# Row-halved transposes into two PSUM banks in the expert units of a two-layer mixer and mixture-of-experts block

## The chip, the cores and the metric

The kernel runs on one core of one Trainium2 chip. The metric is the time of one execution in microseconds (us) of device time; the median of several executions stands for a kernel.

## What is computed

Two layers, each a mixer (a gated spatial MLP and a latent attention, merged) and a channel part. The channel part of layer 0 is a dense SwiGLU, that of layer 1 a top-2-of-8 mixture of experts, on which the change bears. Per expert, with the tokens that chose it as rows:

```
hb = jax.nn.silu(xb @ w1[e]) * (xb @ w3[e])      # xb: tokens x 1024, w1, w3: 1024 x 3584
return hb @ w2[e]                                # w2: 3584 x 1024
```

256 tokens choose two experts each; everything is float32.

## The kernel before

**Units.** The expert stage is 56 units, 8 experts by 7 groups of 512 hidden columns. Four experts are "small" (room for 64 tokens) and four "large" (128 tokens); so 28 units are small and 28 large. Their order is written out by hand:

```
SMALL_AT = (0, 1, 2, 3, 4, 5, 6, 9, 11, 14, 16, 19, 21, 24,
            26, 29, 31, 34, 36, 39, 42, 44, 47, 50, 52, 53, 54, 55)
```

**Weights.** Each unit reads six pieces of 1 MiB (two of `w1`, two of `w3`, two of `w2`) through one queue, SyncE's (SP), into a ring of some 20 buffers (`raw` and, later, others; the trace calls some of them `r`). SP issues a transfer as soon as TensorE (PE) and, for a large unit, VectorE (DVE) have done with what its buffer held. For a large unit ScalarE (ACT, L861) and DVE (L1400) split each piece into a high and a low part (`hi`, `lo`), and PE multiplies three times in fp32r (`three`, L2089 to L2091), 512 columns at a time, with the whole array (the trace writes 128\*128: rows by columns of the array in use). A small unit takes the piece as it is, in float32, and uses the array as two halves side by side (`beside`, L2609, 128\*64); each float32 matmul is two records in the trace.

**Order on PE in unit n** (`unit`): the product with `w1` of unit n, then the turn of the hidden rows of unit n - 1 (`unit_turn`, L2650), then in some units the small jobs below, then the product with `w3` of unit n, then the product with `w2` of unit n - 1 (`unit_down`). The turn takes the hidden rows (tokens on the partitions) and transposes them, 128 columns at a time, into PSUM bank 2: four transposes after a large unit, two after a small one, 28 * 4 + 28 * 2 = 168 in all. ACT (L1160 or L1169) and after a large unit also DVE (L1912) copy the result out, and `unit_down` waits for them (`m_h`). The turn of unit 55 stands inside `unit_down` of unit 54.

**What stands around a turn.** In unit n the matmuls ahead of the turn, and those with `w3` behind it, are 128\*64 when n is small and 128\*128 when n is large. The small jobs between the turn and `w3` are 128\*128: the index rows of an expert (`slot_rows`, L2577), the gather of its tokens (`turn_rows`, L2589), and once the transposes of L2700; for expert i they fall in three units from `PREP_AT`. From the two tables follows:

| around the turn | turns of four | turns of two |
|---|---|---|
| 128\*128 ahead and behind | 10 | 18 |
| 128\*64 ahead and behind | 10 | 5 |
| 128\*64 ahead, 128\*128 behind | 8 | 5 |

`slot_rows` (from the fourth expert on), `turn_rows` and L2700 write PSUM bank 3; ACT (`rows_scaled`, L1141) and DVE (`rows`) read it.

Of the kernel before, what the change touches and what calls it, by code (L numbers as in the profile page):

```python
# [23 lines left out]
P = 128  # L24
D = 1024
SEQ = 256
T = SEQ // P
# [22 lines left out]
GRP = 512  # L50
# [18 lines left out]
f32 = mybir.dt.float32  # L69
f32r = mybir.dt.float32r  # L70
i32 = mybir.dt.int32
ALU = mybir.AluOpType
ACT = mybir.ActivationFunctionType
# [140 lines left out]
HALF_CAP = P // 2  # L214
# [66 lines left out]
Y_BANK = (3, 5)  # L281
X_FIRST = (4, 7, 4, 7)
X_BANK = (1, 3)
CQ_BANK, KR_BANK, V_BANK, U_BANK = (0, 5), (1, 6), (2, 3), (4, 7)
FG_BANK, FU_BANK = (0, 1), (2, 7)
R_BANK = (0, 5)
# [10 lines left out]
def build(nc, A, out):  # L297
    with ExitStack() as ctx:
# [15 lines left out]
        x = sb("x_tok", [P, T, D])  # L314
        r2 = raw[:, NRAW, :]
        r3 = sb("r3", [P, T * D])
        r4 = sb("r4", [P, 4 * 512])
# [16 lines left out]
        ident = sb("ident", [P, P])  # L334
# [111 lines left out]

        def x_small(i):
            return b_whole[SMALL_ITEMS.index(i) % 2][:, :, P:P + HALF_CAP]

        def hT_small(n):  # L450
            return b_whole[0][:, 6:8, 0:P] if n == UNITS_ALL - 1 else b_whole[0][:, 4:6, 0:P]
# [383 lines left out]
        def _(act):  # L835
# [292 lines left out]
            def rows_scaled(i, h):  # L1128

                p, small = PREP_OF[i], i in SMALL_ITEMS  # L1130
                act.wait_ge(m_gath, 2 * p + h + 1)
                owner = {6: 0, 7: 5}.get(i)
                if owner is not None:
                    act.wait_ge(used, NW + last_up_chunk(owner) + 1)
                elif small:
                    wait_emptied(act, LAST_IN[HIDDEN_AT])
                if not small and i > 1:
                    act.wait_ge(m_x, 2 * (i - 1))
                for kk in range(4):
                    k = 4 * h + kk  # L1140
                    m = act.activation(x_small(i)[:, k, :] if small else x_staged[:, k, :],  # L1141
                                       ps[:, 3, kk * P:kk * P + (HALF_CAP if small else P)], ACT.Identity,
                                       scale=AB[:, 3, 0, k:k + 1], bias=AB[:, 3, 1, k:k + 1])
                m.then_inc(m_xf, 1)

# [11 lines left out]
            def hidden_hi(n):  # L1157

                act.wait_ge(m_t, n + 1)
                act.activation(bTh[:, 0:4, 0:P], ps[:, 2, :].rearrange("p (c s) -> p c s", c=4), ACT.Copy).then_inc(m_hh, 1)  # L1160

            def small_silu(n):

# [2 lines left out]
            def small_turned(n):  # L1166

                act.wait_ge(m_t, n + 1)
                act.activation(hT_small(n), ps[:, 2, 0:GRP // 2].rearrange("p (c s) -> p c s", c=2), ACT.Copy).then_inc(m_h, 1)  # L1169

            def weighted_y(i):

# [13 lines left out]
            def unit(n):  # L1186
                i, g = UNITS[n]
                b = max(6 * n - 2, 0)
                if n:
                    moe_hi(b + 2)  # L1190
                else:
                    moe_hi(3, 4)
                if n in FINISH_AT:
                    weighted_y(FINISH_AT[n])
                if n:
                    moe_hi(b + 3)
                    moe_hi(b + 4)
                    (small_turned if SMALL[n - 1] else hidden_hi)(n - 1)
                    moe_hi(b + 5)
                after = b + 6 if n else 4  # L1200
                up_done(n, "w1")
                if SMALL[n]:
                    small_silu(n)
                else:
                    act.activation(h_large, ps[:, 0, :], ACT.Silu).then_inc(m_silu, 1)
                if (i, g) == (END, 3):
                    act.wait_ge(m_gt, 1)
                    act.activation(r4[:, 512:512 + SEQ], ps[:, 3, 0:SEQ], ACT.Copy).then_inc(m_gtc, 1)
                if n in TURN_AT:
                    rows_scaled(*TURN_AT[n])  # L1210
                moe_hi(after if n else 5)
                if n in TURN_AT and TURN_AT[n][0] in LARGE_ITEMS:
                    rows_hi(*TURN_AT[n])
                if n == UNITS_ALL - 1:
                    small_turned(n)
                if n:
                    moe_hi(after + 1)
# [76 lines left out]
        def _(dve):  # L1294
# [571 lines left out]
            def rows(i):  # L1866

                p = PREP_OF[i]
                bank = 4 if p < 3 else 3
                dve.wait_ge(idx_full, p + 1)  # L1870
                dve.tensor_copy(held[:, i, :], ps[:, bank, 0:4]).then_inc(v_rows, 1)
                dve.wait_ge(v_rows, 2 * p + 1)
                dve.scalar_tensor_tensor(srow[:, :], held[:, i, 1:2], ndump[:, :], held[:, i, 0:1], ALU.mult, ALU.add).then_inc(v_rows, 1)
                dve.wait_ge(v_rows, 2 * p + 2)
                if i in SMALL_ITEMS:
                    dve.tensor_scalar(half_row[:, :], srow[:, :], dump[:, :], held[:, i, 3:4], ALU.add, ALU.add).then_inc(half_ready, 1)
                    dve.wait_ge(half_ready, SMALL_ITEMS.index(i) + 1)
                    dve.tensor_scalar(yidx[:, i:i + 1], half_row[:, :], 2.0, upper[:, :], ALU.mult, ALU.add).then_inc(idx_ready, 1)
                else:
                    dve.tensor_scalar(yidx[:, i:i + 1], srow[:, :], dump[:, :], held[:, i, 3:4], ALU.add, ALU.add).then_inc(idx_ready, 1)  # L1880
# [27 lines left out]
            def hidden_lo(n):  # L1908
                dve.wait_ge(m_hh, N_LARGE[n + 1])
                if N_LARGE[n] == 0:  # L1910
                    wait_emptied(dve, LAST_IN[HIDDEN_AT])
                dve.tensor_tensor(bTl[:, 0:4, 0:P], ps[:, 2, :].rearrange("p (c s) -> p c s", c=4),  # L1912
                                  bTh[:, 0:4, 0:P].bitcast(f32), ALU.subtract).then_inc(m_h, 1)

            def small_hidden(n):
                dve.wait_ge(m_silu, n + 1)
# [169 lines left out]
        def _(pe):  # L2086
# [479 lines left out]
            def slot_rows(i):  # L2566

                p = PREP_OF[i]
                if p == 0:
                    pe.wait_ge(first_hot, 1)  # L2570
                else:
                    pe.wait_ge(m_pos, p + 1)
                    pe.wait_ge(idx_ready, p)
                if p >= 3:
                    pe.wait_ge(m_xf, 2 * p - 2)
                for t in range(T):
                    m = pe.matmul(ps[:, 4 if p < 3 else 3, 0:4], r4[:, 512 + t * P:512 + (t + 1) * P], vals[:, t, :], start=(t == 0), stop=(t == T - 1))  # L2577
                m.then_inc(idx_full, 1)

            def turn_rows(i, h):  # L2580

                p = PREP_OF[i]
                pe.wait_ge(idx_ready, p + 1)
                pe.wait_ge(m_xf, 2 * p - 2 + h)
                width = HALF_CAP if i in SMALL_ITEMS else P
                for kk in range(4):
                    k = 4 * h + kk
                    for t in range(T):
                        m = pe.matmul(ps[:, 3, kk * P:kk * P + width], x[:, t, k * P:(k + 1) * P], r4[:, t * P:t * P + width],  # L2589
                                      start=(t == 0), stop=(t == T - 1))  # L2590
                m.then_inc(m_gath, 1)

# [49 lines left out]
            def unit_turn(n):  # L2642

                if SMALL[n]:
                    pe.wait_ge(m_sm, N_SMALL[n + 1])
                else:
                    pe.wait_ge(m_hb, N_LARGE[n + 1])
                src = h_small if SMALL[n] else h_large
                for c in range(2 if SMALL[n] else 4):
                    m = pe.transpose(ps[:, 2, c * P:(c + 1) * P], src[:, c * P:(c + 1) * P], ident[:, :])  # L2650
                m.then_inc(m_t, 1)

            def unit_down(n, turn_next=False):
# [30 lines left out]
            def unit(n):  # L2684
                i, g = UNITS[n]
                if n:
                    pe.wait_ge(m_silu, n)
                unit_up(n, "w1")
                if n:
                    unit_turn(n - 1)  # L2690
                if n == 1:
                    slot_rows(0)
                if n in ROWS_AT:
                    slot_rows(ROWS_AT[n])
                if n in TURN_AT:
                    turn_rows(*TURN_AT[n])
                if (i, g) == (END, 3):
                    pe.wait_ge(m_xf, 2 * EXPERTS - 2)
                    for t in range(T):
                        m = pe.transpose(ps[:, 3, t * P:(t + 1) * P], r4[:, 256 + t * P:256 + (t + 1) * P], ident[:, :])  # L2700
                    m.then_inc(m_gt, 1)
                unit_up(n, "w3")
                if n == 1:
                    pe.wait_ge(ov_ready, 1)
                if n:
                    unit_down(n - 1, turn_next=n == UNITS_ALL - 1)
# [178 lines left out]
```

## Time and profile before

| what | value |
|---|---|
| median of three runs | 1386.73 us (1386.1 to 1387.78) |
| the profiled execution | 1386.74 us |
| its span, first to last instruction | 1385.0 us |
| PE busy | 1363.1 us, 98% of the span |
| DVE, ACT busy | 899.6 us, 672.2 us |
| expert stage | from about 560 us on |
| bytes moved by DMA | 500.56 MB, mean 361 GB/s |

The span lies inside the time of the profiled execution; 1.7 us lie around it. PE's busy time counts matmuls whose ends are modelled and which overlap, so that a stretch with no idle time can still hold short pauses of the array; the starts of the matmuls show these.

### The profile page before, as it was taken

The page shows a single profiled execution, that of the slowest core. Times are in us where ns is not written, and L with a number is a line of the kernel's source. Part 1 is how long each engine was busy: PE and PEld are TensorE (multiplying, and loading weights), DVE is VectorE, ACT ScalarE, POOL GpSimd, SP SyncE. Part 2 cuts the span into 40 slices and gives each one's busy share as a digit, 9 for nine tenths or more (in the row PEclk, how much of TensorE's full clock was granted, in tenths as well). Part 3 has the DMA queues.
Part 4 walks back from the last instruction along what each step waited for, and adds up shares of the span by engine and source line. Part 5 has one row for each costly group of instructions (what it writes and reads, how often), then busy time and mean ns, then how long its engine had stood idle before and what let it go on. Part 6 is the DMA issues. An engine that isn't in the chain of part 4 may idle for free.

```text
span 1385.0 us, 18463 instructions
## 1 busy us (share of the span) xinstructions
PE 1363.1 (98%) x7396; PEld 1034.6 (75%) x7396; DVE 899.6 (65%) x1087; ACT 672.2 (49%) x773; POOL 54.3 (4%) x125
## 2 busy tenths in 40 slices
PE   9999999999999999999999999999999999999995
PEld 6788879878789888557777677777677777777762
DVE  6899979978778765116566575657574665668513
ACT  2773563533468444026365554555463645546311
POOL 6000000000000000100000000000000000000020
PEclk9999999999999999999999999999999999999998
DMA  9948849989554579999999999999999999999995
GB/s 367 418 178 329 327 143 394 397 325 360 187 209 152 226 284 414 368 396 420 421 421 410 422 422 421 419 406 422 421 420 407 420 397 411 423 421 421 420 421 218
DMA packets 72862, 500.56 MB, mean 361 GB/s; under 512 B 8512, under 2 KB 8640, under 8 KB 15298
## 3 DMA queue, kind: packets, MB, share of 16 engines
q1 hardware_dynamic: 69986, 490.91, 87.7%
q0 software_dynamic: 2784, 8.41, 1.6%
q8 instruction: 60, 0.98, 0.3%
q14 instruction: 32, 0.26, 0.1%
HBM read 496.12 MB, written 4.21 MB: 361 GB/s over the span
## 4 chain that ended last, share of the span: by engine, by line
PE 95%; DVE 2%; DMA 2%; ACT 1%; issue 0%; POOL 0%; DVEq 0%; ACTq 0%; POOLq 0%
PE ps L2089 21%; PE ps L2091 21%; PE ps L2090 21%; PE ps L2609 20%; PE ps L2151 2%; PE ps L2589 2%; PE ps L2650 2%; DMA raw<-in_moe_w_dram 2%; PE ps L2315 1%; PE ps L2298 1%; DVE lo L1372 0%; ACT hi L844 0%; PE ps L2305 0%; PE ps L2452 0%; PE ps L2159 0%
## 5 line engine op out<-in xcount | busy, mean ns | idle before, releaser
L1400 DVE TENSOR_TENSOR lo<-raw,hi 128x2048 fp32r<-128x2048 f32 x138 | 311.4, 2287 | 86.6 <-ACT hi L861 86.5
L2089 PE MATMUL ps<-hi,hT_hi 128*128 128x512 f32 (+3 forms) x912 | 355.2, 390 | 3.0 <-DVE hT_lo L1426 1.9
L2091 PE MATMUL ps<-hi,hT_lo 128*128 128x512 f32 (+3 forms) x912 | 349.0, 383 | 0.0
L2090 PE MATMUL ps<-lo,hT_hi 128*128 128x512 f32 (+2 forms) x844 | 322.2, 382 | 0.0
L861 ACT ACTIVATE hi<-raw 128x2048 fp32r<-128x2048 f32 x138 | 257.3, 1915 | 3.7 <-DMA raw<-in_moe_w_dram 3.7
L2089 PEld LDWEIGHTS ps<-hi,hT_hi 128*128 128x128 f32 x912 | 171.3, 188 | 45.7 <-issue 12.5
L2091 PEld LDWEIGHTS ps<-hi,hT_lo 128*128 128x128 f32 x912 | 171.2, 188 | 32.7
L1372 DVE TENSOR_TENSOR lo<-raw,hi 128x2048 fp32r<-128x2048 f32 (+3 forms) x82 | 174.5, 2143 | 26.8 <-ACT hi L844 25.5
L2090 PEld LDWEIGHTS ps<-lo,hT_hi 128*128 128x128 f32 x844 | 158.7, 188 | 27.5
L2089 PE MATMUL ps<-hi,bT_hi 128*128 128x512 f32 (+2 forms) x416 | 163.9, 394 | 0.0
L2609 PE MATMUL ps<-raw,bT_first 128*64 128x256 f32 (+1 forms) x1048 | 159.3, 453 | 4.3 <-DMA raw<-in_moe_w_dram 4.3
L2091 PE MATMUL ps<-hi,bT_lo 128*128 128x512 f32 (+2 forms) x416 | 160.9, 387 | 0.0
L844 ACT ACTIVATE hi<-raw 128x2048 fp32r<-128x2048 f32 (+3 forms) x82 | 144.7, 1798 | 22.6 <-DMA raw<-in_w_fu_dram 15.4
L2090 PE MATMUL ps<-lo,bT_hi 128*128 128x512 f32 (+1 forms) x356 | 137.4, 386 | 0.0
L2609 PEld LDWEIGHTS ps<-raw,bT_first 128*64 128x64 f32 x1048 | 72.2, 137 | 75.9 <-issue 49.5
L1160 ACT ACTIVATE bT_hi<-ps 128x512 fp32r<-128x512 f32 x28 | 16.7, 598 | 194.3 <-PE ps L2650 194.3
L1169 ACT ACTIVATE bT_first<-ps 128x256 f32<-128x256 f32 x28 | 10.7, 384 | 176.8 <-PE ps L2650 176.8
L2089 PEld LDWEIGHTS ps<-hi,bT_hi 128*128 128x128 f32 (+1 forms) x416 | 78.1, 188 | 24.2 <-issue 9.1
L1313 DVE SCALAR_TENSOR_TENSOR raw<-raw,c_rows 128x1024 f32<-128x1024 f32 x80 | 94.6, 1220 | 0.1
L2609 PE MATMUL ps<-raw,bT_second 128*64 128x256 f32 x800 | 92.2, 382 | 0.0
L2091 PEld LDWEIGHTS ps<-hi,bT_lo 128*128 128x128 f32 (+1 forms) x416 | 78.1, 188 | 15.5
L2609 PEld LDWEIGHTS ps<-raw,bT_second 128*64 128x64 f32 x800 | 55.6, 137 | 33.1 <-issue 8.1
(369 smaller groups left out, 1263.4 us busy)
## 6 DMA issues: line engine op xcount, KB each, us to landing
raw<-in_moe_w_dram SPq DMA_DIRECT2D x275, 1024.0 KB, 9.3
r<-in_moe_w_dram SPq DMA_DIRECT2D x52, 1024.0 KB, 9.5
raw<-in_w_ada_dram SPq DMA_DIRECT2D x40, 1024.0 KB, 7.0
raw<-in_w_fd_dram SPq DMA_DIRECT2D x11, 1024.0 KB, 7.4
raw<-in_w_ga_dram SPq DMA_DIRECT2D x8, 1024.0 KB, 5.8
raw<-in_w_gb_dram SPq DMA_DIRECT2D x8, 1024.0 KB, 5.8
raw<-in_w_ab_dram SPq DMA_DIRECT2D x8, 1024.0 KB, 6.0
raw<-in_w_fg_dram SPq DMA_DIRECT2D x8, 1024.0 KB, 7.5
```

The costliest lines, as they stand in the source:

```text
L844: act.activation(high_of(s, e), raw_of(r, e), ACT.Copy).then_inc(hi_done, 1)
L861: act.activation(high_of(s), raw_of(r), ACT.Copy).then_inc(hi_done, 1)
L1313: m = dve.scalar_tensor_tensor(w, w, 1.0, cbc[:, :], ALU.mult, ALU.mult, accum_out=av[:, k:k + 1])
L1372: dve.tensor_tensor(low_of(r, e), raw_of(r, e), high_of(s, e).bitcast(f32), ALU.subtract).then_inc(raw_done, 1)
L1400: dve.tensor_tensor(low_of(r), raw_of(r), high_of(s).bitcast(f32), ALU.subtract).then_inc(raw_done, 1)
L2089: pe.matmul(o, wh, mh, start=first, stop=False)
L2090: pe.matmul(o, wh, ml, start=False, stop=False)
L2091: return pe.matmul(o, wl, mh, start=False, stop=last)
L2151: m = pe.matmul(ps[:, banks[t], 0:width], h0[:, k, t * P:(t + 1) * P], w[:, at:at + width], start=(k == 0), stop=(k == K - 1))
L2589: m = pe.matmul(ps[:, 3, kk * P:kk * P + width], x[:, t, k * P:(k + 1) * P], r4[:, t * P:t * P + width], start=(t == 0), stop=(t == T - 1))
L2609: m = pe.matmul(ps[q * HALF_CAP:(q + 1) * HALF_CAP, bank, 0:width], stationary, w[:, at + q * width:at + (q + 1) * width], start=first, st ...
L2650: m = pe.transpose(ps[:, 2, c * P:(c + 1) * P], src[:, c * P:(c + 1) * P], ident[:, :])
```

## The change

Each transpose of the turn becomes two, one for tokens 0 to 63 and one for tokens 64 to 127. Each reads 64 partitions and streams 64 columns of the identity; the first writes bank 2 and the second bank 3. ACT and DVE read both banks with one instruction, as before in number and in elements, through a pattern that takes 64 values from the one bank and 64 from the other by turns. The jobs that used bank 3 use bank 7, which nothing else uses in this stage until the last scatter.

```diff
+TURN_BANK = (2, 3)
+PREP_BANK = 7
...
+        def halves_turned(n):
+
+            return ps[:, TURN_BANK[0]:TURN_BANK[1] + 1, 0:n * HALF_CAP].rearrange("p h (c s) -> p c h s", c=n)
+
+        def by_half(a):
+            return a.rearrange("p c (h s) -> p c h s", h=2)
...
-                act.activation(bTh[:, 0:4, 0:P], ps[:, 2, :].rearrange("p (c s) -> p c s", c=4), ACT.Copy).then_inc(m_hh, 1)
+                act.activation(by_half(bTh[:, 0:4, 0:P]), halves_turned(4), ACT.Copy).then_inc(m_hh, 1)
...
-                act.activation(hT_small(n), ps[:, 2, 0:GRP // 2].rearrange("p (c s) -> p c s", c=2), ACT.Copy).then_inc(m_h, 1)
+                act.activation(by_half(hT_small(n)), halves_turned(2), ACT.Copy).then_inc(m_h, 1)
...
-                dve.tensor_tensor(bTl[:, 0:4, 0:P], ps[:, 2, :].rearrange("p (c s) -> p c s", c=4),
-                                  bTh[:, 0:4, 0:P].bitcast(f32), ALU.subtract).then_inc(m_h, 1)
+                dve.tensor_tensor(by_half(bTl[:, 0:4, 0:P]), halves_turned(4), by_half(bTh[:, 0:4, 0:P].bitcast(f32)),
+                                  ALU.subtract).then_inc(m_h, 1)
...
-                        m = pe.matmul(ps[:, 3, kk * P:kk * P + width], x[:, t, k * P:(k + 1) * P], r4[:, t * P:t * P + width],
+                        m = pe.matmul(ps[:, PREP_BANK, kk * P:kk * P + width], x[:, t, k * P:(k + 1) * P], r4[:, t * P:t * P + width],
...
                 for c in range(2 if SMALL[n] else 4):
-                    m = pe.transpose(ps[:, 2, c * P:(c + 1) * P], src[:, c * P:(c + 1) * P], ident[:, :])
+                    for h in range(2):
+                        at = slice(h * HALF_CAP, (h + 1) * HALF_CAP)
+                        m = pe.transpose(ps[:, TURN_BANK[h], c * HALF_CAP:(c + 1) * HALF_CAP], src[at, c * P:(c + 1) * P], ident[at, at])
                 m.then_inc(m_t, 1)
```

On PE, in a large unit (unit 18, the turn of large unit 17), before; a row's name gives what is written, then the moving and the stationary operand:

```order
2891 L2091 MATMUL ps<-hi,hT_lo 128x512
2892 L2650 MATMUL ps<-ident,r 128x128 [waits m_hb]
2893 L2650 MATMUL ps<-ident,r 128x128 x3
2894 L2089 MATMUL ps<-hi,hT_hi 128x512 [waits raw_done]
2895 L2090 MATMUL ps<-lo,hT_hi 128x512
```

and with the change (its lines stand 9 to 11 further down):

```order
2891 L2100 MATMUL ps<-hi,hT_lo 128x512
2892 L2661 MATMUL ps<-ident,r 128x64 [waits m_hb]
2893 L2661 MATMUL ps<-ident,r 128x64 x7
2894 L2098 MATMUL ps<-hi,hT_hi 128x512 [waits raw_done]
2895 L2099 MATMUL ps<-lo,hT_hi 128x512
```

Nothing has moved: eight transposes of 64 columns stand where four of 128 stood, with the same waits. The same holds in a small unit (the turn of large unit 38 in unit 39), before:

```order
4131 L2609 MATMUL ps<-raw,bT_first 64x256 x7
4132 L2650 MATMUL ps<-ident,r 128x128 [waits m_hb]
4133 L2650 MATMUL ps<-ident,r 128x128 x3
4134 L2609 MATMUL ps<-raw,bT_first 64x256 [waits raw_full0]
4135 L2609 MATMUL ps<-raw,bT_first 64x256 x7
```

and with the change:

```order
4131 L2618 MATMUL ps<-raw,bT_first 64x256 x7
4132 L2661 MATMUL ps<-ident,r 128x64 [waits m_hb]
4133 L2661 MATMUL ps<-ident,r 128x64 x7
4134 L2618 MATMUL ps<-raw,bT_first 64x256 [waits raw_full0]
4135 L2618 MATMUL ps<-raw,bT_first 64x256 x7
```

Here the row-halved transposes stand between matmuls of the 128\*64 form. On ACT, DVE, GpSimd and SP the order of instructions and waits is the same before and after.

## Rows read from the trace of the kernel before

**Rows 1.** The page: TensorE's granted clock, in tenths, in 40 slices.
```profile
PEclk9999999999999999999999999999999999999998
```

**Rows 2.** Stretches: us, busy time of each engine (records), clock, DMA share, GB/s.
```profile
610.00:910.00 300.00, 300.00 (x1679) 218.32 (x1678) 182.53 (x146) 156.49 (x141) 2.11 (x2) 1.00 1.01 420
910.00:930.00 20.00, 20.00 (x134) 14.12 (x134) 6.07 (x6) 9.06 (x15) 0.99 (x1) 1.00 1.00 392
1040.00:1060.00 20.00, 20.00 (x123) 14.68 (x122) 10.54 (x8) 9.39 (x7) 0.00 (x0) 1.00 0.99 397
1110.00:1130.00 20.00, 20.00 (x128) 15.44 (x128) 8.53 (x7) 8.95 (x11) 0.00 (x0) 1.00 0.98 379
1165.00:1175.00 10.00, 10.00 (x73) 6.89 (x73) 2.89 (x2) 4.94 (x4) 0.97 (x1) 1.00 0.99 387
1180.00:1360.00 180.00, 178.37 (x1028) 124.11 (x1028) 94.65 (x100) 73.99 (x63) 9.61 (x9) 1.00 1.01 421
```

**Rows 3.** Waits from 600 us: who waited for whom: us, times, longest.
```profile
PE ps L2609 <- DMA raw<-in_moe_w_dram: 4.3, 4, 1.6
...
SPq L622 <- PE ps L2091: 413.4, 167, 4.4
```

**Rows 4.** DMA issues from 1110 to 1130 us: count, size, median us to landing.
```profile
raw<-in_moe_w_dram SPq DMA_DIRECT2D x6, 1024.0 KB, 6.5
```

**Rows 5.** DMA issues from 1200 to 1350 us, the same columns.
```profile
raw<-in_moe_w_dram SPq DMA_DIRECT2D x53, 1024.0 KB, 11.2
```

**Rows 6.** The chain that ended last, near the end: start, us, what.
```profile
1347.40 21.25 DMA raw<-in_moe_w_dram
```

**Rows 7.** All matmul records of L2650: duration in ns, least, median, most.
```profile
L2650 PE MATMUL ps<-ident,r x168: 270/272/330, 562.6 to 1361.9; 128*128 128x128 f32 x168
```

**Rows 8.** PE around a turn of four in a large unit: start, us.
```profile
957.45 0.39 PE L2091 MATMUL ps<-hi,hT_lo 128*128 128x512 f32 x1
957.68 0.60 PE L2650 MATMUL ps<-ident,r 128*128 128x128 f32 x4
...
958.35 0.40 PE L2090 MATMUL ps<-lo,hT_hi 128*128 128x512 f32 x1
```

**Rows 9.** The copy-outs behind that turn, on ACT and DVE.
```profile
958.31 0.60 ACT L1160 ACTIVATE bT_hi<-ps 128x512 fp32r<-128x512 f32 x1 [5.28 <-PE ps L2650]
958.95 0.69 DVE L1912 TENSOR_TENSOR bT_lo<-ps,bT_hi 128x512 fp32r<-128x512 f32 x1 [0.75 <-ACT bT_hi L1160]
```

**Rows 10.** PE around a turn of two in a large unit.
```profile
1142.05 0.39 PE L2091 MATMUL ps<-hi,hT_lo 128*128 128x512 f32 x1
...
1142.73 0.39 PE L2090 MATMUL ps<-lo,hT_hi 128*128 128x512 f32 x1
```

**Rows 11.** PE around a turn of four in a small unit.
```profile
1126.11 1.03 PE L2609 MATMUL ps<-r,bT_first 128*64 128x256 f32 x8
1127.07 0.66 PE L2650 MATMUL ps<-ident,r 128*128 128x128 f32 x4
1127.66 1.30 PE L2609 MATMUL ps<-raw,bT_first 128*64 128x256 f32 x10
```

**Rows 12.** PE at a turn with a gather of tokens behind it.
```profile
848.62 0.66 PE L2650 MATMUL ps<-ident,r 128*128 128x128 f32 x4
849.11 0.67 PE L2589 MATMUL ps<-r,x_tok 128*128 128x64 f32 x5
```

**Rows 13.** PE in the dense layer, where 64 rows follow 128 and back.
```profile
286.19 0.39 PE L2091 MATMUL ps<-hi,bT_lo 128*128 128x512 f32 x1
...
286.84 0.39 PE L2090 MATMUL ps<-lo,bT_hi 64*128 64x512 f32 x1
287.08 0.39 PE L2091 MATMUL ps<-hi,bT_lo 64*128 64x512 f32 x1
...
287.73 0.39 PE L2090 MATMUL ps<-lo,bT_hi 128*128 128x512 f32 x1
```

**Rows 14.** PE in the last scatter, four float32 products on alternate row halves.
```profile
1371.49 1.99 PE L2783 MATMUL ps<-r 64*128 64x512 f32 x8 [0.85 <-ACT r L1256]
```

More of the change, by code:

```diff
@@ L1141, in rows_scaled @@
                     m = act.activation(x_small(i)[:, k, :] if small else x_staged[:, k, :],
-                                       ps[:, 3, kk * P:kk * P + (HALF_CAP if small else P)], ACT.Identity,
+                                       ps[:, PREP_BANK, kk * P:kk * P + (HALF_CAP if small else P)], ACT.Identity,
                                        scale=AB[:, 3, 0, k:k + 1], bias=AB[:, 3, 1, k:k + 1])
@@ L1207, in unit @@
                     act.wait_ge(m_gt, 1)
-                    act.activation(r4[:, 512:512 + SEQ], ps[:, 3, 0:SEQ], ACT.Copy).then_inc(m_gtc, 1)
+                    act.activation(r4[:, 512:512 + SEQ], ps[:, PREP_BANK, 0:SEQ], ACT.Copy).then_inc(m_gtc, 1)
                 if n in TURN_AT:
@@ L1868, in rows @@
                 p = PREP_OF[i]
-                bank = 4 if p < 3 else 3
+                bank = 4 if p < 3 else PREP_BANK
                 dve.wait_ge(idx_full, p + 1)
@@ L2576, in slot_rows @@
                 for t in range(T):
-                    m = pe.matmul(ps[:, 4 if p < 3 else 3, 0:4], r4[:, 512 + t * P:512 + (t + 1) * P], vals[:, t, :], start=(t == 0), stop=(t == T - 1))
+                    m = pe.matmul(ps[:, 4 if p < 3 else PREP_BANK, 0:4], r4[:, 512 + t * P:512 + (t + 1) * P], vals[:, t, :], start=(t == 0), stop=(t == T - 1))
                 m.then_inc(idx_full, 1)
@@ L2699, in unit @@
                     for t in range(T):
-                        m = pe.transpose(ps[:, 3, t * P:(t + 1) * P], r4[:, 256 + t * P:256 + (t + 1) * P], ident[:, :])
+                        m = pe.transpose(ps[:, PREP_BANK, t * P:(t + 1) * P], r4[:, 256 + t * P:256 + (t + 1) * P], ident[:, :])
                     m.then_inc(m_gt, 1)
```

## The prediction

> **What bounds the kernel now.** I read the stretches of the expert stage first, since the page's 98% for PE does not say whether PE or the weight stream sets the pace. In the stretches [rows 2] both look full: PE has no idle time from 610 to 1175 us, and the DMA engines' share is 1.01 at 420 or 421 GB/s. The clock is granted in full, 2.4 GHz [rows 1, 2], and I expect no change of it. The waits [rows 3] say that PE waited for data four times, 4.3 us in all, and the chain [rows 6] puts these at the end: the last piece was issued at 1347.40 and landed 21.25 us later. So the end is set by the arrival of the last weights, not by PE. But SP waited for PE in 167 of its transfers behind a large unit's matmuls alone [rows 3], because a buffer has to be given back first. What that is worth is seen where the rate falls: from 1110 to 1130 us the DMA engines moved 379 GB/s, from 1165 to 1175 us 387 GB/s, and from 1180 to 1360 us 421 GB/s without a break [rows 2]. In the first of these a piece landed 6.5 us after its issue [rows 4], behind 1180 us 11.2 us [rows 5]. A piece of 1 MiB takes 1.049 MB / 421 GB/s = 2.49 us to move, so the queue was about two pieces shorter at the dips than later. There the stream lacked issues: it missed (1 - 379/421) \* 20 = 2.0 us and (1 - 387/421) \* 10 = 0.8 us. Behind 1180 us it is a closed train, and the train ends when it ends because of when it started.
>
> From this follows a rule for the sum. What PE gains or loses up to about 1170 us moves the issues up to there, and with them the train and the end. What it gains or loses later falls into a queue of 11.2 us and is not seen, as long as PE is not more than its 4.3 us late at the end.
>
> **The change part by part.** *The edits of ACT and DVE* have the same elements and number. The copy-outs of a turn [rows 9] end at 959.64 us, when PE has still to do the rest of the 24 matmuls with `w3` that it began at about 957.68 + 0.44 = 958.12 us: 24 \* 0.23 = 5.5 us, to 963.6 us. The reading by turns from two banks costs something between nothing and a doubling of 0.60 + 0.69 us, and either lies under this cover of 4.0 us; cost nothing. If that cover were gone, each turn would cost PE up to 1.3 us. *The other bank* for gathers adds no wait: bank 7 is free in this stage, and the waits are unchanged. Cost nothing. It removes no wait on the path either, since PE has none there [rows 3].
>
> *The transposes.* All else is PE's own time in 56 turns. What I need are four prices.
>
> The stream of one transpose of 128 columns: records of 0.272 us [rows 7], four of them in 0.60 us, so they start (0.60 - 0.272) / 3 = 0.109 us apart [rows 8].
>
> The regular distance from one matmul of 512 columns to what follows it is 957.68 - 957.45 = 0.23 us [rows 8].
>
> A turn in a large unit costs little more than its streams: four, from the matmul ahead to the second behind, 958.35 - 957.45 = 0.90 us, less two regular distances = 0.44 us [rows 8]; two, 1142.73 - 1142.05 = 0.68, less 0.46 = 0.22 us [rows 10].
>
> The price of a change of form of the array. In the dense layer, where a product of 64 rows follows one of 128, the matmul ahead and the second behind stand 286.84 - 286.19 = 0.65 us apart, and on the way back 287.73 - 287.08 = 0.65 us, against 0.46 us without a change: 0.19 us each [rows 13]. On the way from 128\*64 to a transpose it is less: the last pair of L2609 ends its stream at 1126.11 + 4 \* 0.214 = 1126.97 us (eight records of 256 columns go in four pairs), the transposes' record begins at 1127.07, and four of them take 0.66 us, which is 0.06 us more than in rows 8, the weight load that was not made ahead [rows 11]. So: 0.10 us of emptying plus 0.06 us of load = 0.16 us into a turn. Where no change follows, none is paid: from the first transpose to the first gather matmul it is 849.11 - 848.62 = 0.49 = 0.06 + 4 \* 0.109 us [rows 12].
>
> The Trainium skill, TensorEngine Tiling (Array Packing), Key Properties, says that changing the tiling mode, and not merely the tile, drains the engine. That is the rule against this change, and rows 13 agree with it, at 0.19 us a time. The same page of the skill, Theoretical Speedup, gives up to twice the speed for a contraction of at most 64; by that alone the sum would be the fastest of the rivals below.
>
> The new transposes' own time is shown by no row. Bounds for one couple of halves: below, 0.054 us, half of 0.109 for half the columns, both halves at once; above, 0.12 us, one behind the other at the 0.06 us of a load. That products on the two row halves, to two banks, run at once is seen in the last scatter: eight records of 512 columns in 1.99 us, the last of them 0.59 long, so starts over 1.40 us [rows 14]; one stream of 512 columns is 0.43 us (twice the 0.214 of 256), and one behind the other they would start over 7 \* 0.43 = 3.0 us. I take the pairs, and since a load of 0.06 us is longer than a stream of 0.054 us, 0.06 us a couple.
>
> Now the turns by their surroundings, counted in the section on the kernel:
>
> - 128\*128 on both sides: two changes of form are new. Four: 0.16 + 4 \* 0.06 + 0.19 = 0.59 against 0.44, +0.15 us; two: 0.16 + 0.12 + 0.19 = 0.47 against 0.22, +0.25 us. 10 \* 0.15 + 18 \* 0.25 = +6.0 us.
> - 128\*64 on both sides: both changes are paid already [rows 11], only the streams shorten by 0.049 us each: -0.20 and -0.10 us. -10 \* 0.20 - 5 \* 0.10 = -2.5 us.
> - 128\*64 ahead, 128\*128 behind: one change is new. 0.19 - 0.20 = -0.01 us for the eight fours, 0.19 - 0.10 = +0.09 us for the five twos: +0.4 us.
>
> Sum +3.9 us of PE. Up to 1172 us fall 8 and 14 of the first kind (+4.7), 6 and 1 of the second (-1.3), and seven fours and all five twos of the third (+0.4): +3.8 us. Of these the queue at the dips can take a little, since a dip is a thin queue and no empty one; I take 0.4 us, so the end moves by +3.4 us. The profiled execution took 1386.74 us, which is the median of the runs; 1386.74 + 3.4 = **1390.1 us**.
>
> **The rivals.** *No overlap of the halves.* If the couple takes 0.109 us or more (two transposes behind each other), the sum has 168 \* 0.049 = 8.2 us more, PE +12.1 us, the end about +11 us: 1397.7 us. For it: no transpose on half the rows is in the trace. Against it: rows 14. Chance 0.12.
>
> *The stream hides it.* If the dips are not for want of issues (small packets of other queues lie there too), the stream of 421 GB/s is the bound throughout, PE's 3.9 us fit into its 4.3 us of waits [rows 3], and the time stays within 1 us: 1387 us. For it: the share is 0.98 or more even in the dips [rows 2]. Against it: the shorter landing times there [rows 4, 5]. Chance 0.14.
>
> *Faster: the turn pays no new change of form.* If weights for one half can be loaded while the other works, or the transposes' own form needs no emptying, then the 28 \* (0.16 + 0.19) + 13 \* 0.19 = 12.3 us of new changes fall away, and PE has -8.4 us. The end follows by what the stream can win back: it missed 2.8 us in these two dips and (1 - 392/421) \* 20 = 1.4 us and (1 - 397/421) \* 20 = 1.1 us in the two before [rows 2], 5.3 us, and lesser ones besides, so -4 to -8 us, 1381 us in the middle. It decides from the point where a change costs less by 3.9 / 12.3, so where a third of the price in rows 13 falls away. For it: half of the 0.19 us is a load that a transpose does faster, which the 0.16 us counts only on the way in. Against it: rows 13 show it in both directions and in the very form, 64\*128. Chance 0.14.
>
> **How the numbers follow.** My forecast has 0.58, with a range of its own of 1388.5 to 1392 us (0.055 to 0.07 us a couple, a change at 0.15 to 0.19 us, 0 to 1.5 us taken by the queue). 0.02 is left for what I have not thought of. The range of 8 in 10 takes in the forecast, the hidden case and the missing overlap, and leaves out the faster one: 1385.5 to 1398 us. A measurement tells 0.2%, or 2.8 us, from no change. Of the forecast's 0.58, about 0.40 lies above +2.8 us and 0.18 below it. Slower: 0.40 + 0.12 + 0.01 = 0.53. Same: 0.18 + 0.14 + 0.01 = 0.33. Faster: 0.14.
>
> **What the changed profile would show.** The turn's records with 64 columns in couples that start a few to some 40 ns apart, with the next couple about 0.06 us later; if they stand evenly 0.05 or 0.06 us apart each, the halves do not overlap. In a large unit, from the matmul ahead of a turn of four to the second behind it 1.05 us instead of 0.90, and 0.93 instead of 0.68 for two; if these are 0.70 and 0.58, no change of form was paid. In a small unit the 1127.07 to 1127.66 us of [rows 11] shortened from 0.59 to 0.39 us. PE's waits for data still only at the end, and shorter there, down from 4.3 us, if the stream took PE's lateness; unchanged or so if it was carried on to the stream. At the dips a lower rate than 379 GB/s and landing times under 6.5 us. The prediction is wrong if the turns are priced rightly and the end has still not moved: then the dips were no want of issues. It is wrong the other way if ACT or DVE, reading two banks by turns, become so slow that PE waits for `m_h` ahead of `unit_down`.

## The result, and the profile after

| kernel | median of its runs, us | least to most | ratio to before, 95% interval |
|---|---|---|---|
| before | 1386.64 | 1385.78 to 1388.07 | |
| changed | 1390.34 | 1389.61 to 1390.81 | 1.0027 (1.002 to 1.0035) |

The changed kernel is 3.7 us slower. Its profiled execution took 1390.04 us with a span of 1388.3 us, against 1386.74 and 1385.0 us, so 3.3 us more of both; the numbers below are from these two executions.

All records of the turn in the changed kernel (L2661 is what was L2650), with the least, median and most ns of one, answer to [rows 7]:

```profile
L2661 PEld LDWEIGHTS ps<-ident,r x336: 134/138/140, 562.6 to 1364.8; 64*128 64x128 f32 x168
L2661 PE MATMUL ps<-ident,r x336: 222/223/275, 562.6 to 1364.9; 64*128 64x64 f32 x168
```

A record is 0.049 us shorter than before (0.272 to 0.223), and there are 336 of them instead of 168. The array is used as 64\*128. Around the turn of four in a large unit that [rows 8] show, PE now has (start, us):

```profile
960.10 0.39 PE L2100 MATMUL ps<-hi,hT_lo 128*128 128x512 f32 x1
960.42 0.46 PE L2661 MATMUL ps<-ident,r 64*128 64x64 f32 x8
960.81 0.50 PE L2098 MATMUL ps<-hi,hT_hi 128*128 128x512 f32 x1
961.15 0.40 PE L2099 MATMUL ps<-lo,hT_hi 128*128 128x512 f32 x1
```

From the matmul ahead to the second behind it are 1.05 us instead of 0.90. The eight transposes themselves are faster, 0.46 us for the group instead of 0.60; but they begin 0.32 us behind the start of the matmul ahead instead of 0.23, and the second matmul behind comes later still. The view merges the eight; in windows that end just behind the start of the first, the second and the third couple it gives, one window a row:

```profile
960.42 0.28 PE L2661 MATMUL ps<-ident,r 64*128 64x64 f32 x2
960.42 0.34 PE L2661 MATMUL ps<-ident,r 64*128 64x64 f32 x4
960.42 0.40 PE L2661 MATMUL ps<-ident,r 64*128 64x64 f32 x6
```

The first two records are 0.27 us long each and together span 0.28 us, so the two halves of a couple start within some 0.01 us of each other. Each later record is 0.22 us long, so the second couple starts 0.34 - 0.22 = 0.12 us behind the first, and from there on a couple adds 0.06 us. Around a turn of two, which answers to [rows 10]:

```profile
1145.63 0.39 PE L2100 MATMUL ps<-hi,hT_lo 128*128 128x512 f32 x1
1145.95 0.34 PE L2661 MATMUL ps<-ident,r 64*128 64x64 f32 x4
...
1146.55 0.39 PE L2099 MATMUL ps<-lo,hT_hi 128*128 128x512 f32 x1
```

0.92 us instead of 0.68. And in a small unit, which answers to [rows 11]:

```profile
1130.81 0.46 PE L2661 MATMUL ps<-ident,r 64*128 64x64 f32 x8
1131.20 1.08 PE L2618 MATMUL ps<-raw,bT_first 128*64 128x256 f32 x8
```

0.39 us from the start of the turn to the group behind it, instead of 0.59: here the change gains. The copy-outs that [rows 9] show have kept their lengths though they now read two banks by turns:

```profile
960.92 0.60 ACT L1169 ACTIVATE bT_hi<-ps 128x512 fp32r<-128x512 f32 x1 [5.43 <-PE ps L2661]
961.55 0.69 DVE L1921 TENSOR_TENSOR bT_lo<-ps,bT_hi 128x512 fp32r<-128x512 f32 x1 [0.71 <-ACT bT_hi L1169]
```

How late PE is along the way is read from the same turn in both kernels. The first turn begins at 562.56 us before and 562.58 us after. Turn 41 begins at 1172.28 us before, and in the changed kernel here:

```profile
1176.25 0.46 PE L2661 MATMUL ps<-ident,r 64*128 64x64 f32 x8
```

So PE lost 3.9 to 4.0 us up to there. The stretches, which answer to [rows 2], show what became of it (the columns are those of that group; the first two rows span the whole time up to 1180 us, of the kernel before and then of the changed one, the others are the changed kernel's):

```profile
610.00:1180.00 570.00, 570.00 (x3164) 416.94 (x3163) 347.42 (x265) 302.70 (x273) 8.17 (x7) 1.00 1.01 416
```

```profile
610.00:1180.00 570.00, 570.00 (x3269) 411.24 (x3268) 343.59 (x263) 298.82 (x271) 8.16 (x7) 1.00 1.01 414
...
910.00:930.00 20.00, 20.00 (x129) 14.09 (x128) 6.69 (x6) 6.86 (x11) 0.99 (x1) 1.00 0.97 379
...
1110.00:1130.00 20.00, 20.00 (x116) 15.91 (x116) 11.41 (x8) 7.04 (x10) 0.00 (x0) 1.00 0.98 382
1165.00:1175.00 10.00, 10.00 (x57) 7.67 (x57) 2.05 (x2) 2.25 (x2) 0.36 (x1) 1.00 1.01 416
1180.00:1360.00 180.00, 180.00 (x1062) 124.65 (x1060) 97.97 (x101) 77.85 (x65) 9.63 (x9) 1.00 1.01 421
```

Up to 1180 us the stream moved 414 GB/s instead of 416; over 570 us that is 570 \* 2/416 = 2.7 us of transfer less (the rates are rounded to 1 GB/s, so 1.4 us more or less). Behind it the rate is 421 GB/s in both. The end of the chain and PE's waits for data answer to [rows 6] and [rows 3]:

```profile
1351.80 20.16 DMA raw<-in_moe_w_dram
```

```profile
PE ps L2618 <- DMA raw<-in_moe_w_dram: 3.5, 4, 1.5
```

The last piece was issued 4.4 us later (1351.80 against 1347.40) and landed 3.3 us later (1371.96 against 1368.65), and PE's waits for data shrank by 0.8 us, to 3.5 us. The landing alone accounts for the whole 3.3 us of the span.

### The profile page after: what moved, and what is told of

It is laid out like the page before. It is cut to its first block, busy times and chain, and to the rows that moved or that the text cites. A ratio compares the mean times of both kernels' runs of the same rounds, so it can differ in the third digit from the quotient of the medians.

```text
span 1388.3 us, 18799 instructions
## 1 busy us (share of the span) xinstructions
PE 1365.7 (98%) x7564; PEld 1028.0 (74%) x7564; DVE 899.5 (65%) x1087; ACT 672.2 (48%) x773; POOL 54.1 (4%) x125
## 4 chain that ended last, share of the span: by engine, by line
PE 92%; DMA 3%; DVE 2%; SPq 1%; ACT 1%; issue 0%; DVEq 0%; ACTq 0%
PE ps L2098 22%; PE ps L2100 21%; PE ps L2099 21%; PE ps L2618 20%; PE ps L2598 2%; DMA raw<-in_w_first_dram 2%; DMA raw<-in_moe_w_dram 1%; PE ps L2661 1%; PE ps L2324 1%; PE ps L2307 1%; DVE lo L1381 0%; ACT hi L853 0%; SPq L622 0%; PE ps L2314 0%; PE ps L2461 0%
```

## The experiments

Each kernel was compared with the kernel before on the same chip: 1386.34 us (27 runs) for the first four, 1386.35 us (18 runs) for the last four.

### The bank alone

```diff
+PREP_BANK = 7
...
-                        m = pe.matmul(ps[:, 3, kk * P:kk * P + width], x[:, t, k * P:(k + 1) * P], r4[:, t * P:t * P + width],
+                        m = pe.matmul(ps[:, PREP_BANK, kk * P:kk * P + width], x[:, t, k * P:(k + 1) * P], r4[:, t * P:t * P + width],
```

> The kernel before, with only the gathers and index rows moved from PSUM bank 3 to bank 7; the turns stay whole, in bank 2. Both theories say no wait hung on bank 3: 0, within 0.5 us of before. A rival that puts part of the change's +3.7 us down to the bank would see +1 us or more here.

Measured: 1386.31 us, ratio 1.0 (0.9991 to 1.0009). By the interval the bank has at most 1.2 us of the 3.7 us. The trace is sharper: from the first turn to turn 41 PE took 609.73 us here and 609.72 us before, so on PE the bank has no part.

### The two halves one behind the other in program order

```diff
-                for c in range(2 if SMALL[n] else 4):
-                    for h in range(2):
+                for h in range(2):
+                    for c in range(2 if SMALL[n] else 4):
```

> The changed kernel with the loops of the turn exchanged: all transposes of tokens 0 to 63 first, then all of tokens 64 to 127, so that neighbours never use different row halves (but for the two in the middle). If the couples of the changed kernel overlap, a couple's 0.06 us becomes 2 * 0.06 us: PE +10 us against the changed kernel, +14 against before, and the end +12 to +14 us against before. If they did not overlap anyway, the time is that of the changed kernel, +3.7 us.

Measured: 1390.29 us, ratio 1.0027 (1.0018 to 1.0037). The time is the one that I had given to "they did not overlap anyway". The trace says otherwise. PE around the same turn of four in this kernel:

```profile
960.01 0.39 PE L2100 MATMUL ps<-hi,hT_lo 128*128 128x512 f32 x1
960.33 0.47 PE L2661 MATMUL ps<-ident,r 64*128 64x64 f32 x8
960.73 0.50 PE L2098 MATMUL ps<-hi,hT_hi 128*128 128x512 f32 x1
961.07 0.40 PE L2099 MATMUL ps<-lo,hT_hi 128*128 128x512 f32 x1
```

The group of eight is 0.47 us long against 0.46 in the changed kernel, and 1.06 against 1.05 us in all. Eight transposes on one another's heels would start over 7 \* 0.06 = 0.42 us and end 0.22 us later, at 0.64 us. A window that ends just behind the start of the group shows that here, too, two transposes start almost at once:

```profile
960.33 0.29 PE L2661 MATMUL ps<-ident,r 64*128 64x64 f32 x2
```

The program's first two are of the same half. So either the second half's transposes overtook those of the first in the array, or two transposes on one row half can start together. This kernel cannot tell the two apart; the one with both transposes on one row half, below, does.

### Three repeated transposes, early and late

In the kernel before, with `28 <= n < 41` in the one and `42 <= n < 55` in the other:

```diff
-                for c in range(2 if SMALL[n] else 4):
+                extra = (0, 1, 0) if 28 <= n < 41 else ()
+                for c in extra + tuple(range(2 if SMALL[n] else 4)):
```

> The kernel before with three transposes repeated in each of the turns 28 to 40 (975 to 1160 us), 13 * 3 * 0.109 = 4.25 us more of PE, no change of form. If what PE loses ahead of about 1170 us is carried on by the weight stream, +3.5 to +4.3 us. If the stream is the bound throughout and hides PE's lateness, 0 to +0.5 us.

> The same three repeated transposes in each of the turns 42 to 54 (1187 to 1354 us), again 4.25 us more of PE. If the end is the arrival of a closed train of transfers behind 1180 us, 0 to +0.5 us, and PE's 4.3 us of waits for data at the end shrink to nearly nothing. If PE is the bound to the end, +4.25 us.

Measured: early 1390.58 us, ratio 1.0028 (1.0016 to 1.0041), +4.2 us; late 1386.96 us, ratio 1.0001 (0.9992 to 1.001), +0.6 us. The same 4.25 us of PE cost all of it ahead of 1170 us and next to nothing behind 1180 us (0.6 us is a little above the 0 to 0.5 us expected, and the interval, -1.1 to +1.4 us, does not tell it from 0). The late kernel's end shows where the time went: PE's waits for data, and the last transfer in its chain:

```profile
PE ps L2609 <- DMA raw<-in_moe_w_dram: 0.9, 2, 0.7
```

```profile
1352.66 16.63 DMA raw<-in_moe_w_dram
```

The last piece was issued 5.3 us later than in [rows 6] and landed 16.63 instead of 21.25 us behind its issue, so only 0.6 us later; PE's waits shrank from 4.3 to 0.9 us. In the early kernel PE still waited 4.1 us at the end: the whole end had moved. Its dip stands where the repeats began to tell:

```profile
1040.00:1060.00 20.00, 20.00 (x124) 14.74 (x123) 8.65 (x8) 8.64 (x7) 0.00 (x0) 1.00 0.95 363
```

363 GB/s, where [rows 2] have 397: the stream ran short of issues.

### The halves only where no change of form is new

The turn of unit n keeps the halves where `HALVED[n]` holds, and is whole, in bank 2, elsewhere (`between` gives the columns of the array that the matmuls ahead of and behind the turn use); ACT and DVE read accordingly.

```diff
+HALVED = [between(n) == (64, 64) for n in range(UNITS_ALL)]
...
+                    if not HALVED[n]:
+                        m = pe.transpose(ps[:, 2, c * P:(c + 1) * P], src[:, c * P:(c + 1) * P], ident[:, :])
+                        continue
```

> The changed kernel with the halves kept only in the 15 turns that have 128*64 matmuls on both sides; the other 41 turns are whole transposes in bank 2 as before. PE: 10 * -0.20 + 5 * -0.10 = -2.5 us, of which -1.3 us fall ahead of 1172 us. If only these are carried on by the weight stream, -1.3 us against before (within its bounds -0.5 to -2); if all of PE's gain counted, -2.5 us; if the stream hides gains, 0. A rival that blames the halves themselves would see it slower than before.

Measured: 1384.83 us, ratio 0.999 (0.9981 to 0.9999), -1.5 us. Of the kernels that leave nothing out it is the only one faster than before, and its interval only just excludes no change. The trace gives PE's share. The first turn (whole here) and turn 41 (in halves, its first couple):

```profile
562.11 0.44 PE L2682 MATMUL ps<-ident,r 128*128 128x128 f32 x2
1170.82 0.28 PE L2686 MATMUL ps<-ident,r 64*128 64x64 f32 x2
```

Between them lie 608.71 us, where the kernel before has 1172.28 - 562.56 = 609.72: PE gained 1.0 us up to there, not the 1.3 us expected. (This execution came to the first turn 0.45 us sooner than the one of before, which is no part of the change; so only distances from the first turn are compared.)

### The halves only where both changes of form are new

```diff
-HALVED = [between(n) == (64, 64) for n in range(UNITS_ALL)]
+HALVED = [between(n) == (128, 128) for n in range(UNITS_ALL)]
```

> The other part alone: the halves only in the 28 turns that have 128*128 matmuls on both sides, all others whole. Each has two new changes of form: PE +5.8 us, of which +4.5 us fall ahead of 1172 us. By the rule of the train +4.1 to +4.5 us against before, so more than the whole change; if the changes of form cost nothing on the path, 0 or below.

Measured: 1391.11 us, ratio 1.0031 (1.002 to 1.0043), +4.8 us. The first turn and turn 41, both whole in this kernel:

```profile
563.30 0.44 PE L2682 MATMUL ps<-ident,r 128*128 128x128 f32 x2
1177.52 0.66 PE L2682 MATMUL ps<-ident,r 128*128 128x128 f32 x4
```

They are 614.22 us apart, so PE lost 4.5 us up to turn 41, as expected, where the changed kernel lost 3.9 to 4.0. The intervals of the two times overlap (+2.8 to +6.0 us and +2.8 to +4.9 us), but on PE half of the turns cost more than all of them together; the turns between 128\*64 matmuls give some of it back.

### Both transposes of a couple on one row half

```diff
-                        at = slice(h * HALF_CAP, (h + 1) * HALF_CAP)
-                        m = pe.transpose(ps[:, TURN_BANK[h], c * HALF_CAP:(c + 1) * HALF_CAP], src[at, c * P:(c + 1) * P], ident[at, at])
+                        low = slice(0, HALF_CAP)
+                        m = pe.transpose(ps[:, TURN_BANK[h], c * HALF_CAP:(c + 1) * HALF_CAP], src[low, c * P:(c + 1) * P], ident[low, low])
```

> The changed kernel with both transposes of a couple reading tokens 0 to 63, so that all use the same row half of the array; the hidden rows of tokens 64 to 127 are left out. Exchanging the loops alone left the time at +3.7 us, since the two halves still ran side by side; here they cannot. If that overlap is what makes a couple 0.062 us, a couple becomes 0.12 us: PE +14 us against before, the end +12 to +14 us. If 64-row transposes were simply that fast one after the other, +3.7 us again.

Measured: 1398.55 us, ratio 1.009 (1.0075 to 1.0106), +12.2 us. PE around the turn of four:

```profile
965.45 0.39 PE L2100 MATMUL ps<-hi,hT_lo 128*128 128x512 f32 x1
965.77 0.71 PE L2661 MATMUL ps<-ident,r 64*128 64x64 f32 x8
966.40 0.50 PE L2098 MATMUL ps<-hi,hT_hi 128*128 128x512 f32 x1
966.74 0.39 PE L2099 MATMUL ps<-lo,hT_hi 128*128 128x512 f32 x1
```

0.71 us for the eight and 1.29 us in all, against 0.46 and 1.05: 0.06 us more for each of four couples. So a transpose on one row half takes 0.06 us, and the changed kernel's couple is that short because its halves run side by side. Windows that end 0.03 and 0.12 us behind the start of this group show one transpose, then two:

```profile
965.77 0.27 PE L2661 MATMUL ps<-ident,r 64*128 64x64 f32 x1
965.77 0.34 PE L2661 MATMUL ps<-ident,r 64*128 64x64 f32 x2
```

On one row half no two start together. With that the open question of the exchanged loops is settled too: there the two that start together must be one of each half, although the program has four of the one ahead of four of the other.

### One transpose per turn

```diff
-                for c in range(2 if SMALL[n] else 4):
+                for c in range(1):
```

> The kernel before with only the first transpose of every turn; the other hidden columns are left out, so that ACT and DVE read old values. PE has 28 * 3 * 0.109 + 28 * 0.109 = 12.2 us less, 9.4 of it ahead of 1172 us. It tells how much of an earlier PE the weight stream can win back: if it can follow PE wholly, -9.4 us; if it wins back only what the dips show as missing, -5 to -6 us; PE's waits for data grow beyond the end. If the stream is the bound throughout, 0.

Measured: 1381.50 us, ratio 0.9968 (0.9956 to 0.998), -4.9 us. The stretch up to 1180 us, and PE's waits for data:

```profile
610.00:1180.00 570.00, 570.00 (x3119) 415.36 (x3118) 354.12 (x268) 307.24 (x276) 8.15 (x7) 1.00 1.01 421
```

```profile
PE ps L2609 <- DMA raw<-in_moe_w_dram: 9.1, 9, 1.9
```

The stream is at 421 GB/s up to 1180 us instead of 416: the dips are gone. PE waits 9.1 us, all of it behind 1180 us. It reaches turn 41 earlier than before by 8.8 us of the 9.4 us expected (counted from the first turn), and the stream could win back only 4.9 us of them. About 5 us is all that a faster PE brings to this expert stage.

## Why the prediction was right, and where it was off

**What bounds the kernel** held. The end is the arrival of a train of transfers that is closed behind 1180 us and takes its start from PE's issues ahead of it: 4.25 us of PE cost 4.2 us early and 0.6 us late. That the stream can be late by all that PE is late, and early by only some 5 us, makes it a bound of two kinds, which the share of 1.01 alone does not show. Side by side, how much later than before PE is at turn 41 (counted from the first turn, in the profiled execution) and how much later the kernel ends (medians):

| kernel | PE at turn 41, us | end, us |
|---|---|---|
| changed | +3.9 | +3.7 |
| loops exchanged | +3.8 | +3.95 |
| early repeats | +4.2 | +4.2 |
| late repeats | 0.0 | +0.6 |
| halves only between 128\*128 | +4.5 | +4.8 |
| halves only between 128\*64 | -1.0 | -1.5 |
| one row half | +11.5 | +12.2 |
| one transpose | -8.8 | -4.9 |

Wherever PE is late at turn 41, the end is late by the same, within 0.7 us. The late repeats, which come behind that turn, are nearly free. Where PE is earlier by far, with one transpose, the end is earlier only by about what the stream had been missing.

**The change of form** is the cause. The forecast took 0.16 us into a turn and 0.19 us out of it from rows of other places. Measured, a turn of four between 128\*128 matmuls grew by 0.15 us and a turn of two by 0.24 us, where 0.15 and 0.25 were forecast. The kernel with these 28 turns alone lost 4.8 us; the one with halves only where no change of form is new gained 1.5 us. The Trainium skill (TensorEngine Tiling (Array Packing), Key Properties) says that a change of tiling mode drains the engine; this trace agrees: of the 1.05 us around a turn of four, less two regular distances (0.46) and four couples of 0.06 us, 0.35 us are left for the two changes, which is the forecast's 0.16 + 0.19.

**The overlap of the halves** was the step that no row of before showed for transposes. It held: a couple takes 0.06 us in the difference between a turn of four and one of two, (1.05 - 0.92) / 2 = 0.065 us with the rounding of the rows; its halves start together; and the kernel on one row half shows the price without the overlap, +12.2 us against the 11 of the rival.

**The turns between 128\*64 matmuls** shortened from 0.59 to 0.39 us, as forecast, but this term came out too large all the same. Alone they made PE 1.0 us earlier at turn 41, where the sum has 1.3 us: of the 0.20 us of a turn of four some 0.04 us is lost again in the matmuls between it and the next turn. What takes it is open. That the end moved by -1.5 us, close to the -1.3 expected, is within the interval of -2.6 to -0.1 us and confirms neither figure.

**The bank, ACT and DVE** cost nothing, as taken: 1386.31 us against 1386.34 for the bank, 0.60 and 0.69 us for the copy-outs, and from 600 us on PE waited for nothing but weights and, once, the input of the last scatter.

**The sum.** PE was 3.9 to 4.0 us late at turn 41 where 3.8 was forecast. By kind: +4.5 us where 4.7 was forecast, -1.0 where -1.3 was, and what is left for the third kind is 0.4 to 0.5 where 0.4 was; so two small errors of opposite sign met in a good total. In the profiled execution 3.3 us of the 3.9 to 4.0 reached the end, so the queue took 0.6 to 0.7 us, where the forecast gave it 0.4; by the medians the loss is 3.7 us, and 3.4 was forecast.

**What was off.** The forecast said what the dips would look like in the changed kernel: under 379 GB/s from 1110 to 1130 us, and landings under 6.5 us after issue. Neither came. That stretch had 382 GB/s, and a piece landed there 6.5 us after its issue, as in [rows 4]:

```profile
raw<-in_moe_w_dram SPq DMA_DIRECT2D x6, 1024.0 KB, 6.5
```

A dip belongs to a place in the program, and the program had moved by up to 4 us under the fixed stretches. But with the stretches moved along, too, the last two dips are no deeper than before: 380 GB/s from 1114 to 1134 us against 379, and 391 from 1169 to 1179 us against 387. What the stream lost, it lost further ahead. Two such places, before:

```profile
730.00:760.00 30.00, 30.00 (x170) 23.06 (x170) 18.23 (x12) 15.60 (x15) 0.00 (x0) 1.00 1.01 409
900.00:940.00 40.00, 40.00 (x228) 30.09 (x227) 24.82 (x20) 23.43 (x25) 0.99 (x1) 1.00 1.01 409
```

and in the changed kernel, moved along by PE's lateness there:

```profile
731.00:761.00 30.00, 30.00 (x175) 23.11 (x174) 18.26 (x12) 15.63 (x15) 0.00 (x0) 1.00 0.99 395
902.00:942.00 40.00, 40.00 (x235) 29.63 (x232) 24.58 (x19) 23.41 (x25) 0.99 (x1) 1.00 0.99 402
```

That is (14 \* 30 + 7 \* 40)/421 = 1.7 us of the 2.7 us that the long stretch shows. So the forecast had read the deepest dips of before as the places where the loss would show, and it showed at shallower ones. Another miss was in an experiment: I expected the exchanged loops to take the overlap away, and they did not.

## What to carry to other kernels

Splitting a product over row halves of the array pays only where the matmuls around it already force a change of form, or where it is long: here going into the other form and out of it costs 0.35 us, and a couple of half transposes saves 0.05 us, so that by this estimate it takes about 0.35/0.05 = 7 couples in a row to pay for it. No run here has more than four. Decide it for each place by what stands ahead and behind, not for the function. And where a transfer stream is full and PE is never idle, ask at which times the issues run thin: here PE's time counted ahead of the last such place and was nearly free behind it, as long as it fitted into PE's 4.3 us of waits at the end.

## What the runs showed that I had not expected

Transposes on the two row halves overlap even when the program has four of one half ahead of four of the other: 1.06 us around the turn against 1.05 for alternating ones, and against 1.29 us when all eight are on one half. In groups as short as these, of eight and of four, the order did not matter.
